# Prompt band attention looped by key block instead of by query block, in a streaming encoder step on eight cores

## The chip, the cores and the metric

The kernel runs on the 8 cores of one Trainium2 chip. Each core does the same program on its own share of the streams: 4 of the 32 prompt streams of 2048 frames, and 4 of the 32 running streams with 64 new frames each. The cores exchange nothing. The metric is the device time in microseconds of the slowest core. A profile gives every instruction of one execution on that core, and the clock that was granted to TensorE (PE), as a share of 2.4 GHz.

## What is computed

One encoder layer: RMSNorm, one input projection to 5120 columns, two mixers (a gated width-3 convolution and banded attention), sigmoid gates, an output projection, a SwiGLU FFN, and a last RMSNorm. The change touches the attention of the prompt streams:

```python
CHUNK = 64; N_HEADS = 8; HEAD_DIM = 64; BAND_CHUNKS = 8; MAX_REL = 128

def band_attend(q, k, v, q_pos, k_pos, rel_bias):
    s = jnp.einsum('bqhd,bkhd->bhqk', q.astype(jnp.float32), k.astype(jnp.float32)) * (HEAD_DIM ** -0.5)
    rel = q_pos[:, None] - k_pos[None, :]
    bias = rel_bias[:, jnp.clip(rel, -MAX_REL, MAX_REL) + MAX_REL].astype(jnp.float32)
    qc = q_pos // CHUNK
    kc = k_pos // CHUNK
    allowed = ((k_pos[None, :] >= 0) & (kc[None, :] <= qc[:, None])
               & (kc[None, :] >= qc[:, None] - BAND_CHUNKS))
    s = jnp.where(allowed[None, None], s + bias[None], NEG_INF)
    p = jax.nn.softmax(s, axis=-1)
    return jnp.einsum('bhqk,bkhd->bqhd', p, v.astype(jnp.float32)).astype(v.dtype)
```

A frame reads its own chunk of 64 and the 8 chunks before it. In blocks of 128 frames, a query block reads five key blocks, j = 0 (the oldest, of which only a part is allowed) to j = 4 (its own). The bias is one constant per head where the distance is 128 or more, which holds for j = 0, 1, 2; for j = 3 and 4 it is a table.

## The kernel before, in words

**Tiles.** A core works through 17 tiles one after the other: 16 prompt tiles of 512 frames (4 per stream; `ti` is the number of the tile in its stream) and one sample tile of 4 x 64 frames. For each tile `proj_phase`, attention, `merge_phase`, `wout_phase`, `ffn1_phase` and `ffn2_phase` follow each other. Weights come in bf16 from a DRAM scratch through a ring of four SBUF slots; SP issues those loads.

**Order.** Every engine runs its instructions in the order in which the Python code calls `P.op`; nothing is reordered. `P.op` records what a call reads and writes, and from that puts semaphore waits on the instructions of other engines (and on a recent instruction of the same engine, PE excepted).

**Attention before.** `attention_phase` makes 32 units for a prompt tile: for each of the 4 query blocks (`sub`) all 8 heads. A unit has up to five key blocks (in the first tile of a stream 1 to 4, since there is nothing before it). `run_attention` runs three parts of different units in one step i: QK and softmax of unit i, PV of unit i-1, normalization of unit i-2.
- QK (L524): one matmul of 128 query columns per key block, scores with keys on partitions and queries on columns. j = 0 to 2 go to one PSUM bank, j = 3 and 4 to another; two pairs of banks alternate.
- Softmax: ACT takes exp of j = 0 to 2 straight from PSUM with the constant bias (L540, up to 384 columns). DVE adds the bias table to j = 3 and 4 (L553, up to 256 columns, PSUM to `sS`), then ACT takes their exp (L560) into `pT`, of which there are two.
- PV (L580): one matmul per key block with `va` as weights, which holds 64 columns of values and 64 of ones, so that the output has 64 rows of results and 64 rows of the sum. j = 0 takes two matmuls of 64 columns, because half of its queries may read only half of its keys. Two output banks alternate.
- Normalization: DVE takes the reciprocal of the 64 sum rows (L594, 64x128) and multiplies (L597) into `oT`.

**After attention.** `merge_phase` multiplies zT and oT by their weights (L498); its first matmuls read zT, the next four oT. DVE then works on the results (L877, L881, L885).

## Time and profile before

| what | value |
|---|---|
| median of 2 runs | 5431.39 us (5431.37 to 5431.41) |
| the profiled execution | 5433.13 us, span of its slowest core 5431.6 us |
| spans of the 8 cores | 5418.4 to 5431.6 us, mean granted PE clock 0.881 to 0.883 |
| first tile of a stream, first QK to last | 488.74 to 544.59 us from the span's start |
| second tile, first QK to last PV | 784.88 to 845.64 us |

The busy share of an engine is an average over stages. A row of the timeline reads: start, duration of the group, engine, line and operation, output from inputs, shapes, count, and in brackets how long the engine was idle before and what ended that. The duration of a matmul runs from its issue to the end of its result, so matmuls that follow each other overlap.

### The profile page before, as it was taken

Reading aid. Unit: us, or ns where it says so; the run is one execution under the profiler, and the core shown is the slowest. Engines: PE = TensorE matmul, PEld = TensorE weight load, DVE = VectorE, ACT = ScalarE, POOL = GpSimd, SP = SyncE. Lnnn points to the kernel's source line nnn. Section 1 sums busy time; section 2 is a strip of 40 time slices with the busy share of each in tenths; the row PEclk is TensorE's granted clock in tenths of the full one; section 3 lists DMA queues with packets and bytes.
Section 4 is the critical chain, followed back from the end, with each engine's and each line's share of the span. In section 5 each row is a group of like instructions: output and inputs, shape, how many; then the busy total and the mean of one; then the engine's idle time right before and its main releaser. Section 6 shows DMA issues by size and latency. Waiting matters only on the chain.

```text
span 5431.6 us, 66314 instructions; the slowest of 8 cores (5418.4 to 5431.6 us)
## 1 busy us (share of the span) xinstructions
PE 4475.4 (82%) x23117; PEld 2190.1 (40%) x23117; DVE 2175.5 (40%) x3635; ACT 1554.4 (29%) x2911; POOL 107.2 (2%) x177
## 2 busy tenths in 40 slices
PE   0007898989897999989896989899997989898977
PEld 0003344444443444444443444444443444444455
DVE  0005334353526253443535362624435363526252
ACT  0002223241422242332412232323323242323232
POOL 1100000000000000000000000000000000000000
PEclk9998998979797979889797979798898979797978
DMA  7993342525243333425252424244352424153444
GB/s 124 127 110 103 115 153 86 172 76 166 83 147 105 130 123 121 147 101 177 76 163 81 160 82 156 92 136 148 101 167 83 165 83 167 71 164 96 144 163 136
DMA packets 159749, 679.12 MB, mean 125 GB/s; under 512 B 24732, under 2 KB 64184, under 8 KB 102736
## 3 DMA queue, kind: packets, MB, share of 16 engines
q1 hardware_dynamic: 95160, 591.47, 33.6%
q0 software_dynamic: 64144, 76.07, 7.9%
q10 hardware_dynamic: 120, 7.34, 0.5%
q8 instruction: 194, 3.18, 0.2%
q14 instruction: 131, 1.07, 0.1%
HBM read 662.73 MB, written 86.54 MB: 138 GB/s over the span
## 4 chain that ended last, share of the span: by engine, by line
PE 72%; DVE 13%; DMA 5%; issue 4%; ACT 3%; another core or an unknown queue 2%; DVEq 0%; SPq 0%; ACTq 0%; POOLq 0%
PE ps L498 47%; PE ps L509 19%; DVE rsum L594 6%; PE ps L580 3%; DMA biasT<-Sdr 3%; DVE sS L553 3%; PE ps L524 2%; DMA Sdr<-rbp 2%; DVE oT L597 1%; PE ps L482 1%; ACT junk L460 1%; DVE xnT L486 1%; ACT xn L474 1%; DVE scr L877 1%
## 5 line engine op out<-in xcount | busy, mean ns | idle before, releaser
L498 PE MATMUL ps<-xnT,wring 128*128 128x512 bf16 (+1 forms) x10880 | 2328.1, 377 | 305.5 <-DVE xnT L486 303.6
L498 PEld LDWEIGHTS ps<-xnT,wring 128*128 128x128 bf16 x10880 | 1073.5, 99 | 1549.8 <-issue 356.6
L509 PE MATMUL ps<-wring,arena 128*128 128x512 bf16 (+1 forms) x2992 | 658.7, 383 | 20.5 <-DVE xnT L486 19.3
L928 DVE TENSOR_TENSOR arena<-ps,scr 128x512 bf16<-128x512 f32 (+1 forms) x374 | 248.4, 675 | 1058.9 <-PE ps L498 804.4
L580 PE MATMUL ps<-pT,va 128*128 128x128 bf16 (+2 forms) x2784 | 418.8, 275 | 304.2 <-DVE oT L597 207.5
L460 ACT ACTIVATE junk<-xbuf 128x1024 bf16<-128x1024 f32 (+1 forms) x204 | 214.0, 1049 | 1222.3 <-DVE xbuf L948 699.8
L594 DVE RECIPROCAL rsum<-ps 64x128 f32<-64x128 f32 (+1 forms) x544 | 506.7, 932 | 17.2 <-issue 0.2
L509 PEld LDWEIGHTS ps<-wring,arena 128*128 128x128 bf16 (+1 forms) x2992 | 296.2, 99 | 376.7 <-issue 35.6
L580 PEld LDWEIGHTS ps<-pT,va 128*128 128x128 bf16 (+1 forms) x2784 | 246.3, 120 | 475.5 <-issue 422.2
L553 DVE TENSOR_TENSOR sS<-ps,biasT 128x256 f32<-128x256 f32 (+2 forms) x576 | 224.2, 391 | 510.9 <-PE ps L524 487.5
L925 ACT ACTIVATE scr<-ps 128x512 f32<-128x512 f32 (+1 forms) x374 | 213.3, 587 | 718.5 <-PE ps L498 717.9
L540 ACT ACTIVATE pT<-ps,cbias 128x384 bf16<-128x384 f32 (+3 forms) x480 | 263.6, 549 | 299.4 <-PE ps L524 297.4
L524 PE MATMUL ps<-qT,kT 64*128 64x128 bf16 (+2 forms) x2400 | 334.8, 294 | 7.6 <-ACT arena L785 5.9
L509 PE MATMUL ps<-wring,merged 128*128 128x512 bf16 (+1 forms) x1088 | 272.9, 412 | 59.5 <-DVE merged L885 59.5
L948 DVE TENSOR_TENSOR xbuf<-ps,xbuf 128x512 f32<-128x512 f32 (+1 forms) x136 | 94.1, 692 | 541.1 <-PE ps L509 541.1
L560 ACT ACTIVATE pT<-sS 128x256 bf16<-128x256 f32 (+2 forms) x576 | 226.4, 394 | 182.9 <-DVE sS L553 121.0
L524 PEld LDWEIGHTS ps<-qT,kT 64*128 64x128 bf16 (+1 forms) x2400 | 201.5, 126 | 108.8 <-issue 101.0
L785 ACT ACTIVATE arena<-ps 128x512 f32<-128x512 f32 (+1 forms) x272 | 157.4, 585 | 259.0 <-PE ps L498 258.9
L509 PEld LDWEIGHTS ps<-wring,merged 128*128 128x128 bf16 (+1 forms) x1088 | 111.9, 105 | 205.4 <-issue 106.4
L597 DVE TENSOR_TENSOR oT<-ps,rsum 64x128 bf16<-64x128 f32 (+1 forms) x544 | 154.9, 285 | 58.6 <-DVE rsum L594 2.3
L482 PE MATMUL ps<-ident,xn 128*128 128x128 bf16 (+1 forms) x1088 | 81.2, 230 | 117.8 <-ACT xn L474 117.8
L708 ACT ACTIVATE scr<-ps 128x512 f32<-128x512 f32 (+1 forms) x68 | 39.8, 586 | 456.1 <-PE ps L498 444.9
(86 smaller groups left out, 2324.3 us busy)
## 6 DMA issues: line engine op xcount, KB each, us to landing
wring<-wsc SPq DMA_DIRECT2D x442, 1024.0 KB, 5.9
wring<-wsc SPq DMA_DIRECT2D x102, 768.0 KB, 5.5
xbuf<-xp SPq DMA_DIRECT2D x16, 2048.0 KB, 12.3
yp<-xbuf POOLq DMA_DIRECT2D x64, 512.0 KB, 5.2
wsc<-w POOLq DMA_DIRECT2D x22, 512.0 KB, 107.3
wsc<-w_in POOLq DMA_DIRECT2D x7, 1024.0 KB, 87.8
wsc<-w POOLq DMA_DIRECT2D x4, 1024.0 KB, 80.2
kp<-scr POOLq DMA_DIRECT2D x16, 256.0 KB, 2.7
```

The source lines that it names most:

```text
L460: P.op("act", lambda e: e.activation(out=junk.ap(0, [[1, 1024]], pn=SUB), in_=xap, func=AF.Square, accum_out=st.ap(0, [[1, 1]], pn=SUB)), ...
L498: P.op("pe", lambda e, kc=kc: e.matmul(psf[b].ap(0, [[1, TTk]]), lhsT=wu.ap(kc, c0, 128), rhs=rhs_t.ap(kc * 512, [[1, TTk]]), start=(kc == ...
L509: P.op("pe", lambda e, i=i, kc=kc: e.matmul(psf[b].ap(0, [[1, 512]], pn=SUB), lhsT=lhs_t.ap((kc_base + kc) * 512 + sub * SUB, [[1, SUB]]), ...
L524: P.op("pe", lambda e, bank=bank, col=col, kt=kt, kcol0=kcol0, nk=nk: e.matmul(psf[bank].ap(col, [[1, NQ]], pn=nk), lhsT=kt.ap(hc * 512 + ...
L540: P.op("act", lambda e, j0=j0, nj=nj: e.activation(out=pT[pb].ap(j0 * 128, [[128, nj], [1, NQ]]), in_=psf[bankA].ap(j0 * 128, [[128, nj], ...
L553: P.op("dve", lambda e, jj=jj, nj=nj, nk=nk: e.tensor_tensor(out=sS[sb].ap(jj * 128, [[128, nj], [1, NQ]], pn=nk), in0=psf[bankB].ap(jj * ...
L560: P.op("act", lambda e, j0=j0, jj=jj, nj=nj, nk=nk: e.activation(out=pT[pb].ap(j0 * 128, [[128, nj], [1, NQ]], pn=nk), in_=sS[sb].ap(jj * ...
L580: P.op("pe", lambda e, i=i, j=j, kp0=kp0, kn=kn, q0=q0, qn=qn, vt=vt, voff=voff: e.matmul(psf[obank].ap(ocol + q0, [[1, qn]]), lhsT=vt.ap( ...
L594: P.op("dve", lambda e: e.reciprocal(out=rsum[ri].ap(0, [[1, NQ]], p0=drow, pn=64), in_=psf[obank].ap(ocol, [[1, NQ]], p0=srow, pn=64)), r ...
L597: P.op("dve", lambda e: e.tensor_tensor(out=oT.ap(hc * 512 + ocol0, [[1, NQ]], p0=drow, pn=64), in0=psf[obank].ap(ocol, [[1, NQ]], p0=drow ...
L925: P.op("act", lambda e, b=bs[cc], si=si: e.activation(out=scr[si].ap(0, [[1, TTk]]), in_=psf[b].ap(0, [[1, TTk]]), func=AF.Silu), reads=r_ ...
L928: P.op("dve", lambda e, b=bs[2 + cc], si=si, c=c: e.tensor_tensor(out=arena_bf.ap(c * 512, [[1, TTk]]), in0=psf[b].ap(0, [[1, TTk]]), in1= ...
```

## The change

It adds a function `attention_prompt` that all prompt tiles use; the sample tile keeps `attention_phase`.
- The outer loop is over the 8 heads, the inner over the key blocks that any of the tile's four query blocks reads: 8 (the four of the tile before, called -4 to -1 here, and the tile's own 0 to 3), or 4 in a stream's first tile. In one step a key block is the stationary operand once and the query blocks that read it are side by side as moving columns.
- The query blocks for which this key block is j = 3 or 4 ("high": 0, 0, 0, 1, 2, 2, 2 and 1 of them for blocks -4 to 3) go to one of two banks 2 and 3, are added to the bias table by DVE and then go through exp. The others ("low": 1, 2, 3, 3, 2, 1, 0 and 0) go to bank 4 or 5 and through exp with the constant bias. Blocks -4 to -2 have no high part. The bias table is stored with j = 4 before j = 3, so that two query blocks side by side are one add.
- PV of step i-1 comes after QK and softmax of step i. The output of a head, 512 columns, gathers in one bank (6 or 7 by the head's parity); PV is one matmul per key block, or two where j = 0 is among its columns (blocks -4 to -1).
- After the last PV of a head, one reciprocal of 64x512 and one multiply of 64x512.
- `pT` has three buffers. `crow`, the buffer of the convolution's last rows, gives way to a `scr` buffer.

```diff
...
@@ -235,7 +236,7 @@
         biasT = sbt("biasT", [128, 8, 2, 128], F32)
         cbias = sbt("cbias", [128, 8], F32)
         sS = [sbt(f"sS{i}", [128, 2, 128], F32) for i in range(2)]
-        pT = [sbt(f"pT{i}", [128, 5, 128], BF16) for i in range(2)]
+        pT = [sbt(f"pT{i}", [128, 5, 128], BF16) for i in range(3)]
         rsum = [sbt(f"rsum{i}", [128, 128], F32) for i in range(2)]
         merged = sbt("merged", [128, 8, 512], BF16)
         scr = [sbt(f"scr{i}", [128, 512], F32) for i in range(NSCR)]
@@ -250,7 +251,6 @@
         identf = sbt("identf", [128, 128], F32)
         rows = sbt("rows", [16, 1040], F32)
         cst = sbt("cst", [128, 4, 8], F32)
-        crow = sbt("crow", [8, 512], F32)
 
         psf = []
         psb = []
@@ -280,7 +280,7 @@
         r_sgb = lambda m: [r_gran[16 + 2 * m], r_gran[17 + 2 * m]]
         r_act = lambda c: [r_gran[c]]
         r_sS = [R(), R()]
-        r_pT = [R(), R()]
+        r_pT = [R(), R(), R()]
         r_rsum = [R(), R()]
         r_merged = [R() for _ in range(8)]
         r_scr = [R() for _ in range(NSCR)]
@@ -367,13 +367,13 @@
                                                       in_=bass.AP(rbp, h * RBW, [[0, 128], [1, RBW]])),
                      writes=[r_Sdr], dma=f"c{h % 4}")
             for h in range(NH):
-                for jj, j in enumerate((3, 4)):
+                for jj, j in enumerate((4, 3)):
                     off = h * 128 * RBW + 128 * (4 - j) + 127
                     P.op("sp", lambda e, h=h, jj=jj, off=off: e.dma_start(
                         out=biasT.ap((h * 2 + jj) * 128, [[1, 128]]),
                         in_=bass.AP(Sdr, off, [[RBW - 1, 128], [1, 128]])),
                         reads=[r_Sdr], writes=[r_bias], dma=f"c{(h * 2 + jj) % 4}")
-            P.op("dve", lambda e: e.memset(biasT.ap(128, [[256, 8], [1, 64]], p0=64, pn=64), MASKV),
+            P.op("dve", lambda e: e.memset(biasT.ap(0, [[256, 8], [1, 64]], p0=64, pn=64), MASKV),
                  writes=[r_bias])
 
         cvi = 0
@@ -544,16 +544,14 @@
             high = [j for j in js if j >= 3]
             if not high:
                 return
-            if all(nks[j] == 128 for j in high):
-                groups = [(high[0], len(high), 128)]
-            else:
-                groups = [(j, 1, nks[j]) for j in high]
+            groups = [(j, 1, nks[j]) for j in high]
             for (j0, nj, nk) in groups:
                 jj = j0 - 3
-                P.op("dve", lambda e, jj=jj, nj=nj, nk=nk: e.tensor_tensor(
+                assert nj == 1
+                P.op("dve", lambda e, jj=jj, nj=nj, nk=nk, j0=j0: e.tensor_tensor(
                     out=sS[sb].ap(jj * 128, [[128, nj], [1, NQ]], pn=nk),
                     in0=psf[bankB].ap(jj * 128, [[128, nj], [1, NQ]], pn=nk),
-                    in1=biasT.ap((h * 2 + jj) * 128, [[128, nj], [1, NQ]], pn=nk), op=ALU.add),
+                    in1=biasT.ap((h * 2 + (4 - j0)) * 128, [[128, nj], [1, NQ]], pn=nk), op=ALU.add),
                     reads=r_S[sb] + [r_bias], writes=[r_sS[sb]])
             for (j0, nj, nk) in groups:
                 jj = j0 - 3
@@ -764,15 +762,17 @@
                                 out=psf[bcs].ap(c2 * 128, [[1, 128]], pn=ncs), in_=cst.ap(c2 * 8, [[1, ncs]]),
                                 identity=identf.ap(0, [[1, 128]])),
                                 reads=[r_cst, r_const], writes=r_bank[bcs])
-                        P.op("dve", lambda e, bcs=bcs, ncs=ncs: e.tensor_copy(out=crow.ap(0, [[1, 512]], pn=ncs),
-                                                                              in_=psf[bcs].ap(0, [[1, 512]], pn=ncs)),
-                             reads=r_bank[bcs], writes=[r_crow])
+                        sic = next_scr()
+                        P.op("dve", lambda e, bcs=bcs, ncs=ncs, sic=sic: e.tensor_copy(
+                            out=scr[sic].ap(0, [[1, 512]], pn=ncs), in_=psf[bcs].ap(0, [[1, 512]], pn=ncs)),
+                            reads=r_bank[bcs], writes=[r_scr[sic]])
                         if prompt:
                             d_ap = bass.AP(convp, g["seq"] * 2 * CD, [[CD, 2], [1, CD]])
                         else:
                             d_ap = bass.AP(convs, 0, [[CD, 8], [1, CD]])
-                        P.op("pool", lambda e, d_ap=d_ap, ncs=ncs: e.dma_start(out=d_ap, in_=crow.ap(0, [[1, 512]], pn=ncs)),
-                             reads=[r_crow], dma="cs", is_out=True)
+                        P.op("pool", lambda e, d_ap=d_ap, ncs=ncs, sic=sic: e.dma_start(
+                            out=d_ap, in_=scr[sic].ap(0, [[1, 512]], pn=ncs)),
+                            reads=[r_scr[sic]], dma="cs", is_out=True)
             for gi in range(4):
                 wu = take_unit(f"g{gi}")
                 for mm_ in range(4):
@@ -786,6 +786,110 @@
                                                                      in_=psf[b].ap(0, [[1, TTk]]), func=AF.Sigmoid),
                          reads=r_bank[b], writes=rr)
                 done_unit()
+
+        def attention_prompt(t):
+            g = tile_geom(t)
+            ti = g["ti"]
+            cur, prev = ti % 2, (ti - 1) % 2
+            qb0 = ti * 4
+            kblocks = []
+            for kbg in range(max(0, qb0 - 4), qb0 + 4):
+                s_lo = max(kbg, qb0) - qb0
+                s_hi = min(kbg + 4, qb0 + 3) - qb0
+                st_ = cur if kbg >= qb0 else prev
+                subs = list(range(s_lo, s_hi + 1))
+                js = [kbg - (qb0 + sb_) + 4 for sb_ in subs]
+                nh = sum(1 for j in js if j >= 3)
+                kblocks.append(dict(kbg=kbg, set=st_, kb=kbg % 4, s_lo=s_lo, n=len(subs), nh=nh, js=js))
+            Hb, Lb, Ob = (2, 3), (4, 5), (6, 7)
+            steps = [(h, kbi) for h in range(NH) for kbi in range(len(kblocks))]
+            nsteps = len(steps)
+            info = [None] * nsteps
+            cnt = {"H": 0, "L": 0, "p": 0, "s": 0}
+
+            def do_qk_softmax(i):
+                h, kbi = steps[i]
+                kbk = kblocks[kbi]
+                hp, hc = h % 2, h // 2
+                st_, kb, s_lo, n, nh = kbk["set"], kbk["kb"], kbk["s_lo"], kbk["n"], kbk["nh"]
+                nl = n - nh
+                pb = cnt["p"] % 3
+                cnt["p"] += 1
+                lhs = kT[st_].ap(hc * 512 + kb * 128, [[1, 128]], p0=hp * 64, pn=64)
+                kres = r_kT[st_][hc]
+                if nh:
+                    hb = Hb[cnt["H"] % 2]
+                    cnt["H"] += 1
+                    si = cnt["s"] % 2
+                    cnt["s"] += 1
+                    P.op("pe", lambda e: e.matmul(psf[hb].ap(0, [[1, nh * 128]]), lhsT=lhs,
+                                                  rhs=qT.ap(hc * 512 + s_lo * 128, [[1, nh * 128]], p0=hp * 64, pn=64),
+                                                  start=True, stop=True),
+                         reads=[kres, r_qT[hc]], writes=r_bank[hb])
+                    jfirst = kbk["js"][0]
+                    boff = (h * 2 + (4 - jfirst)) * 128
+                    P.op("dve", lambda e: e.tensor_tensor(out=sS[si].ap(0, [[1, nh * 128]]),
+                                                          in0=psf[hb].ap(0, [[1, nh * 128]]),
+                                                          in1=biasT.ap(boff, [[1, nh * 128]]), op=ALU.add),
+                         reads=r_bank[hb] + [r_bias], writes=[r_sS[si]])
+                    P.op("act", lambda e: e.activation(out=pT[pb].ap(0, [[1, nh * 128]]),
+                                                       in_=sS[si].ap(0, [[1, nh * 128]]), func=AF.Exp),
+                         reads=[r_sS[si]], writes=[r_pT[pb]])
+                if nl:
+                    lb = Lb[cnt["L"] % 2]
+                    cnt["L"] += 1
+                    P.op("pe", lambda e: e.matmul(psf[lb].ap(0, [[1, nl * 128]]), lhsT=lhs,
+                                                  rhs=qT.ap(hc * 512 + (s_lo + nh) * 128, [[1, nl * 128]], p0=hp * 64, pn=64),
+                                                  start=True, stop=True),
+                         reads=[kres, r_qT[hc]], writes=r_bank[lb])
+                    P.op("act", lambda e: e.activation(out=pT[pb].ap(nh * 128, [[1, nl * 128]]),
+                                                       in_=psf[lb].ap(0, [[1, nl * 128]]), func=AF.Exp,
+                                                       bias=cbias.ap(h, [[1, 1]])),
+                         reads=r_bank[lb] + [r_const], writes=[r_pT[pb]])
+                info[i] = pb
+
+            def do_pv(i):
+                h, kbi = steps[i]
+                kbk = kblocks[kbi]
+                hp, hc = h % 2, h // 2
+                st_, kb, s_lo, n = kbk["set"], kbk["kb"], kbk["s_lo"], kbk["n"]
+                pb = info[i]
+                ob = Ob[h % 2]
+                vres = r_va[st_][kb]
+                voff = kb * 768 + hc * 192 + hp * 64
+                first, last = (kbi == 0), (kbi == len(kblocks) - 1)
+                q0 = s_lo * 128
+                if kbk["js"][-1] == 0:
+                    mms = [(0, 128, 0, n * 128 - 64), (64, 64, n * 128 - 64, 64)]
+                else:
+                    mms = [(0, 128, 0, n * 128)]
+                for mi, (kp0, kn, c0, cn) in enumerate(mms):
+                    P.op("pe", lambda e, kp0=kp0, kn=kn, c0=c0, cn=cn, mi=mi: e.matmul(
+                        psf[ob].ap(q0 + c0, [[1, cn]]),
+                        lhsT=va[st_].ap(voff, [[1, 128]], p0=kp0, pn=kn),
+                        rhs=pT[pb].ap(c0, [[1, cn]], p0=kp0, pn=kn),
+                        start=(first and mi == 0), stop=(last and mi == len(mms) - 1), skip_group_check=True),
+                        reads=[vres, r_pT[pb]], writes=r_bank[ob])
+                if last:
+                    ri = next_scr()
+                    srow = 64 if hp == 0 else 0
+                    drow = 0 if hp == 0 else 64
+                    rs = scr[ri]
+                    P.op("dve", lambda e: e.reciprocal(out=rs.ap(0, [[1, 512]], p0=drow, pn=64),
+                                                       in_=psf[ob].ap(0, [[1, 512]], p0=srow, pn=64)),
+                         reads=r_bank[ob], writes=[r_scr[ri]])
+                    P.op("dve", lambda e: e.tensor_tensor(out=oT.ap(hc * 512, [[1, 512]], p0=drow, pn=64),
+                                                          in0=psf[ob].ap(0, [[1, 512]], p0=drow, pn=64),
+                                                          in1=rs.ap(0, [[1, 512]], p0=drow, pn=64), op=ALU.mult),
+                         reads=r_bank[ob] + [r_scr[ri]], writes=r_oT[hc])
+
+            state["nb"] = 2
+            for i in range(nsteps + 1):
+                if i < nsteps:
+                    do_qk_softmax(i)
+                if i >= 1:
+                    do_pv(i - 1)
+            state["nb"] = 8
 
         def attention_phase(t):
             g = tile_geom(t)
@@ -987,7 +1091,10 @@
             if t + 1 < NT and dbg >= 2:
                 load_x(t + 1)
             if dbg >= 3:
-                attention_phase(t)
+                if tiles[t][0] == "p" and DBG_NEWATT:
+                    attention_prompt(t)
+                else:
+                    attention_phase(t)
 
             if dbg >= 4:
                 merge_phase(t)
```

How the order changes, on PE, for one head of a stream's second tile. `ps` are PSUM banks. Before, two units (each one head and one query block); QK is L524, PV is L580:

```order
L524 MATMUL ps<-qT,kT 128x128 x5
L580 MATMUL ps<-pT,va 128x64 x2
L580 MATMUL ps<-pT,va 128x128 x4
L524 MATMUL ps<-qT,kT 128x128 x5
L580 MATMUL ps<-pT,va 128x64 x2
L580 MATMUL ps<-pT,va 128x128 x4
```

Now, from QK of key block -1 to PV of block 2 of one head (L825 is QK of the high part, L841 QK of the low part, L867 PV):

```order
L825 MATMUL ps3<-qT,kT0 128x128
L841 MATMUL ps5<-qT,kT0 128x384
L867 MATMUL ps7<-pT0,va0 128x320
L867 MATMUL ps7<-pT0,va0 128x64
L825 MATMUL ps2<-qT,kT1 128x256
L841 MATMUL ps4<-qT,kT1 128x256
L867 MATMUL ps7<-pT1,va0 128x448
L867 MATMUL ps7<-pT1,va0 128x64
L825 MATMUL ps3<-qT,kT1 128x256
L841 MATMUL ps5<-qT,kT1 128x128
L867 MATMUL ps7<-pT2,va1 128x512
L825 MATMUL ps2<-qT,kT1 128x256
```

Where eleven matmuls of two groups alternated, one or two wide ones of QK now alternate with one or two of PV.

On DVE, at the same place, before:

```order
L597 TENSOR_TENSOR oT<-ps7,rsum1 64x128
L553 TENSOR_TENSOR sS0<-ps3,biasT 128x256
L594 RECIPROCAL rsum0<-ps6 64x128
L597 TENSOR_TENSOR oT<-ps6,rsum0 64x128
L553 TENSOR_TENSOR sS1<-ps5,biasT 128x256
```

and now, one head and the first add of the next (L831 is the bias add, L878 and L881 the normalization):

```order
L831 TENSOR_TENSOR sS0<-ps2,biasT 128x128
L831 TENSOR_TENSOR sS1<-ps3,biasT 128x256
L831 TENSOR_TENSOR sS0<-ps2,biasT 128x256
L831 TENSOR_TENSOR sS1<-ps3,biasT 128x256
L831 TENSOR_TENSOR sS0<-ps2,biasT 128x128
L878 RECIPROCAL scr2<-ps6 64x512
L881 TENSOR_TENSOR oT<-ps6,scr2 64x512
L831 TENSOR_TENSOR sS1<-ps3,biasT 128x128
```

The adds, which alternated with short reciprocals, now stand together between two long ones.

## Rows read from the trace of the kernel before

**Rows 1.** The page, busy us, share of the span and instructions by engine.

```profile
PE 4475.4 (82%) x23117; PEld 2190.1 (40%) x23117; DVE 2175.5 (40%) x3635; ACT 1554.4 (29%) x2911; POOL 107.2 (2%) x177
```

**Rows 2.** Windows, attention of tile 2: us; busy PE, PEld, DVE, ACT, POOL; PEclk, DMA.

```profile
784.90:846.30 61.40, 47.96 (x353) 30.82 (x353) 51.54 (x93) 33.76 (x66) 0.00 (x0) 0.54 0.16 52
```

**Rows 3.** Groups of the whole run by shape: count, busy us, mean ns, idle before.

```profile
L594 DVE RECIPROCAL rsum<-ps 64x128 f32<-64x128 f32 x512 | 489.0, 955 | 16.2 <-issue 0.2
...
L540 ACT ACTIVATE pT<-ps,cbias 128x384 bf16<-128x384 f32 x384 | 223.3, 582 | 265.3 <-PE ps L524 264.9
...
L553 DVE TENSOR_TENSOR sS<-ps,biasT 128x256 f32<-128x256 f32 x480 | 201.2, 421 | 391.6 <-PE ps L524 377.0 <-issue 1.5 <-ACT pT L540 0.5
L560 ACT ACTIVATE pT<-sS 128x256 bf16<-128x256 f32 x480 | 200.4, 418 | 132.2 <-DVE sS L553 80.9 <-PE ps L580 13.3 <-ACT pT L540 1.7
...
L597 DVE TENSOR_TENSOR oT<-ps,rsum 64x128 bf16<-64x128 f32 x512 | 147.8, 289 | 55.2 <-DVE rsum L594 2.3
...
L877 DVE TENSOR_TENSOR scr<-ps,arena 128x512 f32<-128x512 f32 x128 | 87.8, 686 | 8.9 <-PE ps L498 7.8 <-issue 0.2
...
L594 DVE RECIPROCAL rsum<-ps 64x64 f32<-64x64 f32 x32 | 17.8, 555 | 1.0
...
L540 ACT ACTIVATE pT<-ps,cbias 128x128 bf16<-128x128 f32 x32 | 11.8, 369 | 7.0 <-PE ps L524 5.9
...
L560 ACT ACTIVATE pT<-sS 128x128 bf16<-128x128 f32 x32 | 9.5, 309 | 30.7 <-DVE sS L553 23.3 <-PE ps L580 7.3
...
L553 DVE TENSOR_TENSOR sS<-ps,biasT 128x128 f32<-128x128 f32 x32 | 8.8, 284 | 112.7 <-PE ps L524 107.7 <-PE ps L580 4.5 <-issue 0.2
```

**Rows 4.** Timeline of all engines in the steady part of tile 2's attention.

```profile
799.93 0.29 DVE L597 TENSOR_TENSOR oT<-ps,rsum 64x128 bf16<-64x128 f32 x1
...
800.48 0.92 PE L580 MATMUL ps<-pT,va 128*128 128x64 bf16 x6 [0.40 <-DVE oT L597]
...
801.33 0.71 PE L524 MATMUL ps<-qT,kT 64*128 64x128 bf16 x5
...
802.14 0.58 ACT L540 ACTIVATE pT<-ps,cbias 128x384 bf16<-128x384 f32 x1 [0.87 <-PE ps L524]
802.15 0.43 DVE L553 TENSOR_TENSOR sS<-ps,biasT 128x256 f32<-128x256 f32 x1
...
802.61 0.95 DVE L594 RECIPROCAL rsum<-ps 64x128 f32<-64x128 f32 x1
802.82 0.42 ACT L560 ACTIVATE pT<-sS 128x256 bf16<-128x256 f32 x1
...
803.66 0.29 DVE L597 TENSOR_TENSOR oT<-ps,rsum 64x128 bf16<-64x128 f32 x1
```

**Rows 5.** Timeline, first QK, first PV, first matmul on oT, of tiles 1 and 2.

```profile
488.74 0.23 PE L524 MATMUL ps<-qT,kT 64*128 64x128 bf16 x1
...
547.34 1.87 PE L498 MATMUL ps<-oT,wring 128*128 128x512 bf16 x4 [0.47 <-DVE oT L597]
...
784.88 0.52 PE L524 MATMUL ps<-qT,kT 64*128 64x128 bf16 x10
...
787.63 0.42 ACT L560 ACTIVATE pT<-sS 128x256 bf16<-128x256 f32 x1
...
788.20 0.65 PE L580 MATMUL ps<-pT,va 128*128 128x64 bf16 x6 [2.79 <-ACT pT L560]
...
848.40 1.86 PE L498 MATMUL ps<-oT,wring 128*128 128x512 bf16 x4
```

**Rows 6.** Timeline, tile 1, units of one key block each.

```profile
495.03 0.29 DVE L553 TENSOR_TENSOR sS<-ps,biasT 128x128 f32<-128x128 f32 x1
...
495.33 0.26 PE L580 MATMUL ps<-pT,va 128*128 128x128 bf16 x1 [1.18 <-DVE sS L553]
...
495.52 0.31 ACT L560 ACTIVATE pT<-sS 128x128 bf16<-128x128 f32 x1 [1.45 <-DVE sS L553]
495.53 0.28 PE L524 MATMUL ps<-qT,kT 64*128 64x128 bf16 x1
```

More of the change, by code:

```diff
@@ L32 @@
 DBG_PIPE = int(_os.environ.get('PIPE', '1'))
+DBG_NEWATT = int(_os.environ.get('NEWATT', '1'))
 class Res:
```

## The prediction

> **What bounds the kernel now.** I read the page's busy shares first [rows 1]: PE is busy for 82% of the span, DVE for 40%, so outside attention this kernel waits for matmuls. The change touches only the attention of the 16 prompt tiles, so I then cut that stage out of the trace [rows 2]: in the second tile of a sequence DVE is busy for 51.5 of 61.4 us, PE (whose busy time holds its pipeline latency) for 48.0 at a granted clock of 0.54, so mostly at the lower of its two levels (1.2 GHz), ACT for 33.8. The reciprocals are the largest item [rows 3]: 512 of 955 ns. The timeline of the steady units [rows 4] shows what limits the stage. From the end of one DVE multiply (800.22) the PV matmuls start after 0.26 us, the next QK 0.85 later, they last 0.71, the bias add starts 0.11 after their end, lasts 0.43, then come the reciprocal (0.95) and the multiply, which ends at 803.95: 3.73 us for two units, 1.87 each. DVE is in this loop, but PE's two groups are too, and nothing in it waits for an exp. From the first QK to the first matmul that reads oT, a tile with a previous tile takes 848.40 - 784.88 = 63.5 us, the first tile of a sequence 547.34 - 488.74 = 58.6 [rows 5].
>
> **What the change does to the counts.** Per head and tile (with a previous tile) 20 QK matmuls become 11 and 24 PV become 12, with the same columns; four reciprocals of 128 become one of 512. For the first, PE was not waited for by its count alone, so fewer instructions are worth only what the loop lets through. For the second: 64 elements cost 555 ns and 128 cost 955 [rows 3], so 6.25 ns each; one of 512 is 0.955 + 384 x 0.00625 = 3.36 us. If instead the four simply add, it is 3.82; I take 3.36, since two widths show the slope, and keep 3.82 as the upper end. The multiply of 512 is taken as 0.69 (128x512 from PSUM, [rows 3]). The pair costs 4.05 us where the four pairs cost 4.98.
>
 The trace disagrees: by that rate 128 elements alone would take more than the 955 ns measured.
>
> **What it does to the order.** DVE takes its instructions in order. Before, each add waits behind one 0.95 us reciprocal; now the five adds of a head (key blocks -1 to 3, counted from the tile's first) all stand between one 3.36 us reciprocal and the next. PE issues QK of step i+1 and then PV of step i, so only two steps are in flight, and the last PV of a head must follow its last add, exp and QK one after another. The three steps without an add (blocks -4 to -2) run under the reciprocal, and cost nothing: three exps of 0.37 to 0.58 and some 1000 columns of matmul against 4.05 us of cover.
>
> Prices of the hops: PE end to DVE or ACT 0.10 [rows 4]; DVE end to ACT 0.20 (495.32 to 495.52) [rows 6]; between two exps that write the same pT 0.10 (802.72 to 802.82) [rows 4]; ACT end to PE 0.15 (788.05 to 788.20) [rows 5]; DVE end to PE 0.26 [rows 4]. Matmuls at the clock of [rows 2]: 0.107 us per 128 columns (five take 0.71, one 0.28 [rows 4, 6]), turning from PV to QK 0.09 more (495.33 to 495.53 is 0.20 for 128 columns [rows 6]).
>
> One head of a tile with a previous tile, from DVE free to DVE free, on the path that ends last (exps and adds from [rows 3]):
> - block -1: add 0.28, hop 0.20, exp 0.31, gap 0.10, exp of 384 0.58, hop 0.15: 1.62
> - PV of 448+64 columns, then the turn: 0.43 by columns alone, 0.75 with what [rows 4] shows above its columns (0.85 for 640, so 0.32); two matmuls, not six, so I take 0.70: 2.32
> - block 1: QK of 256 0.40, hop 0.10, add 0.42, hop 0.20, exp 0.42, gap 0.10, exp of 128 0.37, hop 0.15: 4.48
> - PV of 384 and the turn 0.41: 4.89
> - block 3: QK 0.29, hop 0.10, add 0.28, hop 0.20, exp 0.31, hop 0.15: 6.22
> - last PV 0.27, hop 0.10: 6.59
> - reciprocal 3.36, gap 0.10, multiply 0.69, gap 0.04: 10.78
>
> Blocks 0 and 2 run beside this (exps of block 0 end at 2.5, with 256 columns halfway between the rows of 128 and 384, before PE gets to its PV at 2.6; the add of block 2 is done by 4.1). Eight heads are 86.2. Ahead of them stands a lead-in: before, the first PV came 3.3 us after the first QK [rows 5]; here two more steps follow it before the first add is due: 4.0. With the last hop the stage is 90.4 us against 63.5: **+26.9 us, in 12 tiles +323**.
>
> In the first tile of a sequence (four blocks, all with adds) the adds of blocks 1 and 2 are ready when DVE comes free: add 0.42, hop 0.20, exp 0.42, gap 0.10, exp 0.37, hop 0.15, PV 0.41, QK 0.39 with its hop, add 0.28, hop 0.20, exp 0.31, hop 0.15, PV and hop 0.37, and the same 4.19 at the end: 7.96. Eight are 63.7, with a lead-in of 2.5 and the hop 66.4 against 58.6: **+7.8, in 4 tiles +31**.
>
> The rest: convp rows now go through scr instead of crow, the same DVE copy and DMA, five times in the program, zero (the copy is 2x512 under the gate matmuls that follow; without that cover it is one 0.69 us copy each). The sample tile already had one add per block; zero. After the last head PE waits some 4 us for oT; the merge may run cold for longer: 0 to 1.2 us per tile, since DVE leads there; I take zero and keep 19 us for the range. Sum: 5433 (the profiled execution, 2 us over the median) + 354 = 5787, less 2 for the median, 5785; I say **5780**.
>
> **Rivals.**
> - *PE at full clock in the new stage.* At the higher level the first six PV last 0.65, not 0.92 [rows 4, 5]. My path would lose 0.37 on the first PV, 0.12 and 0.21 on block 1, 0.12 on block 3 and the last PV: 0.8 per head, 0.3 in the first tiles. 96 x 0.8 + 32 x 0.3 = 87: 5695. For it: dense PE work for three steps under each reciprocal. Against it: the same columns now lie in 10.8 instead of 7.9 us per head, and the stage was already at 0.54. 10%.
> - *The reciprocal costs 3.82.* 128 x 0.46 = 59: 5840. 5%.
> - *DVE's work decides, not the chain: faster.* This is the other side: if the adds' waits were hidden, a head would cost DVE's busy time, 1.82 of adds, 4.05 and 0.3 of gaps, 6.2 us (5.9 in first tiles). The stages would take 53.6 and 49.7 us: 12 x 9.9 + 4 x 8.9 = 154 less, 5280. It needs some 4.6 us of waits per head to vanish; the point of break-even is a head of 7.4. For it: DVE is the busiest and gets 7 instead of 12 instructions per head. Against it: DVE's order has nothing to run while it waits for the chain, because the next head's adds stand behind the reciprocal. 3%. The Trainium skill (same page, The TRN2 errata) speaks for this side: a fixed cost is paid per instruction, so one large tile beats many small. [rows 3] agree (155 ns of fixed cost per reciprocal), and it is in my 3.36.
> - *The chain is much shorter than its hops add up to.* With a head of 8.6 the time is +2%. The chain part would have to be 4.4, not 6.6; only matmul prices are that soft, and they give 0.8. 5%.
>
> **The numbers.** Forecast 77%, the rivals as given. The range takes in full clock with slightly shorter hops (5680) and the dear reciprocal or the cold merge with 0.1 to 0.2 us more per head (5850). About 2% is what can be told from no change: faster 0.03, within 2% 0.05, slower 0.92.
>
> **What would show it.** One 64x512 reciprocal near 3.36 us; DVE at about 60% in the stage with 4 to 5 us of waits per head, named PE and standing at adds and reciprocals; heads 10.8 us apart (8.0 in first tiles); a stage of 90 us; clock near 0.5; no change outside. A head near 6 to 7 us, or a stage whose adds slip in ahead of the reciprocal, would prove me wrong; so would a PE busy without pause.

## The result, and the profile after

The changed kernel takes 5753 us (five executions, 5749 to 5756) against 5432 us: ratio 1.058, 95% interval 1.054 to 1.062, slower. Some executions of every kernel here run with a lower granted clock on the cores of one die, or of both, and take longer; all times and rows below are of executions, or in `e2_lag2`, `e4_fill` and `e5_lnexp` of cores, without that. The profiled execution took 5753.57 us, 320 more than the 5433.13 of the one before.

The page of the changed kernel, busy us by engine, then groups by line (count, busy, mean ns, idle before). They answer to [rows 1] and [rows 3].

```profile
PE 4485.4 (78%) x20781; PEld 1968.5 (34%) x20781; DVE 2068.5 (36%) x2963; ACT 1597.8 (28%) x3199; POOL 107.2 (2%) x177
...
L867 PE MATMUL ps<-pT,va 64*128 64x64 bf16 (+8 forms) x1280 | 428.0, 355 | 554.9 <-ACT pT L845 487.0
...
L831 DVE TENSOR_TENSOR sS<-ps,biasT 128x256 f32<-128x256 f32 (+1 forms) x608 | 216.5, 371 | 877.5 <-PE ps L825 513.0
L878 DVE RECIPROCAL scr<-ps 64x512 f32<-64x512 f32 x128 | 429.4, 3355 | 98.4 <-PE ps L867 97.3
...
L835 ACT ACTIVATE pT<-sS 128x256 bf16<-128x256 f32 (+1 forms) x608 | 228.0, 375 | 586.2 <-DVE sS L831 521.2
L845 ACT ACTIVATE pT<-ps,cbias 128x128 bf16<-128x128 f32 (+2 forms) x640 | 296.9, 466 | 106.3 <-PE ps L841 63.0
```

PE runs 2336 matmuls fewer than before and DVE 672 instructions fewer. DVE's busy time fell by 107 us, PE's hardly moved, and the kernel is 320 us longer. The reciprocal of 512 columns costs 3355 ns, the value that the slope of [rows 3] gave. Idle time now stands before the adds (877 us over the whole run) and before PV, where it is put down to the exps (487 us).

The ends of the stage, PE's timeline (as [rows 5]): the first QK and the first matmul on oT, of tile 1 and of tile 2.

```profile
493.99 0.28 PE L825 MATMUL ps<-qT,kT 64*128 64x256 bf16 x1
...
560.00 0.58 PE L498 MATMUL ps<-oT,wring 128*128 128x512 bf16 x1 [2.78 <-DVE oT L881]
...
797.98 0.34 PE L841 MATMUL ps<-qT,kT 64*128 64x128 bf16 x2
...
885.29 1.01 PE L498 MATMUL ps<-oT,wring 128*128 128x512 bf16 x2 [2.75 <-DVE oT L881]
```

The first tile takes 560.00 - 493.99 = 66.0 us (before 58.6), the second 885.29 - 797.98 = 87.3 (before 63.5). 4 x 7.4 + 12 x 23.8 = 315. Measured in the same way on all 16 prompt tiles the stages take 1311.5 us against 1004.3, so 307 of the 320 us are in this stage. Another 12 lie in the stretches between the stages. They do not come from a colder merge: in the 20 us behind the stage of tile 2 the granted clock is 0.84 in both kernels. What they are is open.

One head of tile 2, the slowest of the tile, all engines, from one reciprocal to the next (L831 add, L835 exp of the high part, L845 exp of the low part, L867 PV, L825 and L841 QK, L878 and L881 normalization). It answers to [rows 4].

```profile
818.49 3.35 DVE L878 RECIPROCAL scr<-ps 64x512 f32<-64x512 f32 x1 [0.97 <-PE ps L867]
...
821.95 0.69 DVE L881 TENSOR_TENSOR oT<-ps,scr 64x512 bf16<-64x512 f32 x1
822.67 0.62 DVE L831 TENSOR_TENSOR sS<-ps,biasT 128x128 f32<-128x128 f32 x2
823.06 0.31 ACT L835 ACTIVATE pT<-sS 128x128 bf16<-128x128 f32 x1 [3.02 <-DVE sS L831]
823.46 0.58 ACT L845 ACTIVATE pT<-ps,cbias 128x384 bf16<-128x384 f32 x1
...
824.18 0.70 PE L867 MATMUL ps<-pT,va 128*128 128x448 bf16 x2 [2.98 <-ACT pT L845]
...
824.65 0.39 PE L825 MATMUL ps<-qT,kT 64*128 64x256 bf16 x1
...
825.15 0.42 DVE L831 TENSOR_TENSOR sS<-ps,biasT 128x256 f32<-128x256 f32 x1 [1.85 <-PE ps L841]
...
825.67 0.42 ACT L835 ACTIVATE pT<-sS 128x256 bf16<-128x256 f32 x1 [0.76 <-DVE sS L831]
...
826.18 0.37 ACT L845 ACTIVATE pT<-ps,cbias 128x128 bf16<-128x128 f32 x1
...
826.69 0.48 PE L867 MATMUL ps<-pT,va 128*128 128x384 bf16 x1 [0.67 <-ACT pT L845]
...
827.10 0.28 PE L825 MATMUL ps<-qT,kT 64*128 64x128 bf16 x1
...
827.91 0.29 DVE L831 TENSOR_TENSOR sS<-ps,biasT 128x128 f32<-128x128 f32 x1 [1.36 <-PE ps L867]
828.35 0.31 ACT L835 ACTIVATE pT<-sS 128x128 bf16<-128x128 f32 x1 [1.29 <-DVE sS L831]
...
828.80 0.26 PE L867 MATMUL ps<-pT,va 128*128 128x128 bf16 x1 [0.87 <-ACT pT L835]
...
829.17 3.36 DVE L878 RECIPROCAL scr<-ps 64x512 f32<-64x512 f32 x1 [0.97 <-PE ps L867]
```

Read down the starts. The reciprocal and multiply hold DVE from 818.49 to 822.64. Only then comes the first add (822.67), and behind it the chain goes from engine to engine: exp, exp (823.46, 0.58), PV 824.18, QK 824.65, add 825.15, exp, exp, PV 826.69, QK 827.10, add 827.91, exp 828.35, PV 828.80, and the next reciprocal at 829.17. Each of these starts only when the one before it has ended, or, for the QKs, when PE's queue has got past the PV before it. The window of this head, columns as in [rows 2]:

```profile
818.49:829.17 10.68, 6.04 (x24) 1.73 (x23) 5.81 (x7) 4.49 (x11) 0.00 (x0) 0.50 0.00 1
```

No engine is busy for more than 6.0 of 10.68 us, PE at 0.50 of its clock. The eight reciprocals of the tile follow each other at 10.2 to 10.7 us, 10.4 in the mean.

### The profile page after: what moved, and what is told of

Same layout as the page of the kernel before. It is cut to its first block, busy times and chain, and to the rows that moved or that the text cites. A ratio compares the mean times of both kernels' runs of the same rounds, so it can differ in the third digit from the quotient of the medians.

```text
span 5752.0 us, 62561 instructions; the slowest of 8 cores (5744.8 to 5752.0 us)
## 1 busy us (share of the span) xinstructions
PE 4485.4 (78%) x20781; PEld 1968.5 (34%) x20781; DVE 2068.5 (36%) x2963; ACT 1597.8 (28%) x3199; POOL 107.2 (2%) x177
## 4 chain that ended last, share of the span: by engine, by line
PE 67%; DVE 13%; ACT 6%; DMA 5%; issue 5%; another core or an unknown queue 2%; DVEq 0%; ACTq 0%; SPq 0%; POOLq 0%
PE ps L498 44%; PE ps L509 18%; DVE scr L878 7%; PE ps L867 3%; DMA biasT<-Sdr 3%; ACT pT L835 2%; DVE sS L831 2%; ACT pT L845 2%; DMA Sdr<-rbp 2%; PE ps L482 1%; PE ps L825 1%; ACT junk L460 1%; DVE xnT L486 1%; ACT xn L474 1%
## 5 line engine op out<-in xcount | busy, mean ns | idle before, releaser
L867 PE MATMUL ps<-pT,va 64*128 64x64 bf16 (+8 forms) x1280 | 428.0, 355 | 554.9 <-ACT pT L845 487.0
L831 DVE TENSOR_TENSOR sS<-ps,biasT 128x256 f32<-128x256 f32 (+1 forms) x608 | 216.5, 371 | 877.5 <-PE ps L825 513.0
L878 DVE RECIPROCAL scr<-ps 64x512 f32<-64x512 f32 x128 | 429.4, 3355 | 98.4 <-PE ps L867 97.3
L867 PEld LDWEIGHTS ps<-pT,va 128*128 128x128 bf16 (+1 forms) x1280 | 132.0, 103 | 893.0 <-issue 872.3
L835 ACT ACTIVATE pT<-sS 128x256 bf16<-128x256 f32 (+1 forms) x608 | 228.0, 375 | 586.2 <-DVE sS L831 521.2
L845 ACT ACTIVATE pT<-ps,cbias 128x128 bf16<-128x128 f32 (+2 forms) x640 | 296.9, 466 | 106.3 <-PE ps L841 63.0
L841 PE MATMUL ps<-qT,kT 64*128 64x128 bf16 (+2 forms) x640 | 246.3, 388 | 3.7 <-ACT arena L785 3.7
L825 PE MATMUL ps<-qT,kT 64*128 64x256 bf16 (+1 forms) x608 | 211.8, 348 | 0.5 <-ACT arena L785 0.5
L498 PE MATMUL ps<-oT,wring 128*128 128x512 bf16 (+1 forms) x544 | 154.9, 413 | 38.0 <-DVE oT L881 37.7
L498 PE MATMUL ps<-zT,wring 128*128 128x512 bf16 (+1 forms) x544 | 163.9, 432 | 9.1 <-DVE oT L881 9.0
```

The lines of the kernel that those rows point to most:

```text
L498: P.op("pe", lambda e, kc=kc: e.matmul(psf[b].ap(0, [[1, TTk]]), lhsT=wu.ap(kc, c0, 128), rhs=rhs_t.ap(kc * 512, [[1, TTk]]), start=(kc == ...
L825: P.op("pe", lambda e: e.matmul(psf[hb].ap(0, [[1, nh * 128]]), lhsT=lhs, rhs=qT.ap(hc * 512 + s_lo * 128, [[1, nh * 128]], p0=hp * 64, pn ...
L831: P.op("dve", lambda e: e.tensor_tensor(out=sS[si].ap(0, [[1, nh * 128]]), in0=psf[hb].ap(0, [[1, nh * 128]]), in1=biasT.ap(boff, [[1, nh ...
L835: P.op("act", lambda e: e.activation(out=pT[pb].ap(0, [[1, nh * 128]]), in_=sS[si].ap(0, [[1, nh * 128]]), func=AF.Exp), reads=[r_sS[si]], ...
L841: P.op("pe", lambda e: e.matmul(psf[lb].ap(0, [[1, nl * 128]]), lhsT=lhs, rhs=qT.ap(hc * 512 + (s_lo + nh) * 128, [[1, nl * 128]], p0=hp * ...
L845: P.op("act", lambda e: e.activation(out=pT[pb].ap(nh * 128, [[1, nl * 128]]), in_=psf[lb].ap(0, [[1, nl * 128]]), func=AF.Exp, bias=cbias ...
```

## The experiments

All are made from the changed kernel (`after`), but for `e9_wide_recip`, which starts from the kernel before. Lines left out of an edit are marked "...". Their ratios are to runs of the kernel before on the same chip. The chain is the walk from engine to engine read above. The order theory is the prediction's: since DVE keeps its order and only two steps are in flight, nothing runs beside the chain, and the reciprocal and the chain add up. The clock theory: the loss is TensorE at its lower level. The cover theory: the reciprocal is hidden, only the chain is longer.

### PV two steps behind

```diff
-            for i in range(nsteps + 1):
+            for i in range(nsteps + 2):
...
-                if i >= 1:
-                    do_pv(i - 1)
+                if i >= 2:
+                    do_pv(i - 2)
```

> The changed kernel with PV two steps behind QK instead of one (three steps in flight; all three pT buffers in use), nothing else. Order theory (DVE runs in order, the head's five adds stand between two long reciprocals, and with only two steps in flight the chain QK, add, exp, PV is walked nearly serially): QKs of blocks -1, 0 and 1 are then already done when DVE comes free, so the part of a head from DVE free to the reciprocal falls from 6.3 to about 5.0 us in the later tiles and from 3.7 to about 2.0 in the first tiles. Sum 12 x (8 x 1.3) + 4 x (8 x 1.7) = 180 us less: about 5570 (5540 to 5620). Clock theory (the loss is TensorE running at its lower level): nothing that raises the clock is changed, under 30 us less.

Measured: 5592 us (one execution), 161 less. DVE's timeline of one head, tile 2:

```profile
807.37 3.36 DVE L879 RECIPROCAL scr<-ps 64x512 f32<-64x512 f32 x1 [0.97 <-PE ps L868]
810.83 0.68 DVE L882 TENSOR_TENSOR oT<-ps,scr 64x512 bf16<-64x512 f32 x1
811.44 0.60 DVE L832 TENSOR_TENSOR sS<-ps,biasT 128x128 f32<-128x128 f32 x2
812.47 0.42 DVE L832 TENSOR_TENSOR sS<-ps,biasT 128x256 f32<-128x256 f32 x1 [0.43 <-PE ps L826]
814.34 0.42 DVE L832 TENSOR_TENSOR sS<-ps,biasT 128x256 f32<-128x256 f32 x1 [1.44 <-PE ps L826]
815.10 0.29 DVE L832 TENSOR_TENSOR sS<-ps,biasT 128x128 f32<-128x128 f32 x1 [0.34 <-PE ps L826]
816.49 3.35 DVE L879 RECIPROCAL scr<-ps 64x512 f32<-64x512 f32 x1 [1.10 <-PE ps L868]
```

From DVE free (811.44) to the next reciprocal are 5.05 us; in the changed kernel they are 6.50 in the head shown and 6.13 to 6.33 in the others of the tile. The add of block 1 now starts 1.0 us behind that point (812.47) where it started 2.5 us behind it (825.15 - 822.67), as the order theory had it. The heads are 9.2 us apart in the mean instead of 10.4.

### Reciprocal of 128 columns

```diff
...
-e.reciprocal(out=rs.ap(0, [[1, 512]], ...), in_=psf[ob].ap(0, [[1, 512]], ...))
+e.reciprocal(out=rs.ap(0, [[1, 128]], ...), in_=psf[ob].ap(0, [[1, 128]], ...))
```

> The changed kernel with the reciprocal taken of 128 of a head's 512 sum columns only (0.96 us instead of 3.36); the multiply reads old values for the other 384, so this part of the computation is left out. Order theory: the reciprocal is wholly exposed, since no add of the next head can pass it, so each head is 2.4 us shorter, 128 x 2.4 = 307 us less: about 5450 (5440 to 5490, the upper end if the three steps without an add then become visible). Cover theory (the reciprocal lies under the three steps without an add, and the loss is the longer chain alone): the 12 later tiles would gain little, only the 4 first tiles 32 x 2.4 = 77: about 5675. Clock theory: under 30 us less.

Measured: 5429 us (one execution), 324 less, a little more than the order theory's range. All engines, one head of tile 2 (rows between are left out), and a window of 50 us of the same stage:

```profile
813.93 0.95 DVE L878 RECIPROCAL scr<-ps 64x128 f32<-64x128 f32 x1 [0.92 <-PE ps L867]
...
814.99 0.69 DVE L881 TENSOR_TENSOR oT<-ps,scr 64x512 bf16<-64x512 f32 x1
...
815.72 0.29 DVE L831 TENSOR_TENSOR sS<-ps,biasT 128x128 f32<-128x128 f32 x1
...
822.02 0.96 DVE L878 RECIPROCAL scr<-ps 64x128 f32<-64x128 f32 x1 [0.92 <-PE ps L867]
```

```profile
800.00:850.00 50.00, 38.59 (x138) 11.27 (x137) 21.36 (x43) 26.22 (x63) 0.00 (x0) 0.50 0.00 1
```

The head is 8.09 us, and the heads of the tile are 8.01 apart in the mean, 2.4 less than 10.4. That is what was taken out of the reciprocal, so it was bare. The 16 stages together are 304 us shorter; the other 20 us lie outside them. The steps without an add hardly show even now: the add of block 0 is no longer ready when DVE comes free, but from there to the next reciprocal it is 6.30 us (815.72 to 822.02), no more than in the changed kernel. The cover theory falls. So does the clock theory: nearly all of the loss is gone and the granted clock is still 0.50.

### Filler matmuls in PE's waits

```diff
...
+            def filler(k):
+                for _ in range(k):
+                    P.op("pe", ... matmul(psf[0] 128x512, lhsT=zT, rhs=zT) ...)
...
+                    filler({4: 6, 6: 2, 0: 2}.get(kbi, 0))
```

> The changed kernel with extra 128x512 matmuls (zT by zT into the idle PSUM bank 0, read by nobody) placed in PE's waits: in the later tiles six before the PV of block -1, two before that of block 1, two before that of block 3; in first tiles two, two and four. They keep PE busy so that its granted clock can rise. Clock theory: with the clock near 1.0 in the stage most of the 320 us come back: under 5600. Order theory: PE is not what a head waits for; at full clock a head is at best 0.8 us shorter (0.3 in first tiles), 87 us less, and the extra matmuls give some of it back: 5670 to 5780, and the heads stay 9.6 us or more apart.

Measured: 5767 us (one execution), 14 more. Windows of the same 50 us of tile 2's stage, the changed kernel and then this one:

```profile
815.00:865.00 50.00, 29.33 (x111) 8.68 (x110) 28.60 (x35) 21.01 (x52) 0.00 (x0) 0.50 0.00 1
```

```profile
815.00:865.00 50.00, 42.76 (x161) 12.92 (x161) 27.80 (x33) 20.55 (x52) 0.00 (x0) 0.69 0.00 1
```

PE is busy for 42.8 instead of 29.3 us and the granted clock rose from 0.50 to 0.69, but the eight reciprocals of the tile still follow each other at 9.9 to 10.8 us, 10.4 in the mean as before. Over all later tiles the mean is 10.3 instead of 10.4, over the first tiles 8.1 instead of 7.8. The run speaks against the clock theory, but it is weaker evidence than `e3_recip128`: the clock did not reach 1.0, and the fillers stand in PE's queue themselves. That the gain of faster matmuls (at most 0.8 us a head in the prediction) and the price of the fillers cancel is my reading; no run took them apart.

### The reciprocal on ACT

```diff
...
-P.op("dve", ... reciprocal(out=rs, in_=psf[ob]) ...)
+P.op("act", ... activation(out=rs, in_=psf[ob], func=AF.Ln) ...)
+P.op("act", ... activation(out=rs, in_=rs, func=AF.Exp, scale=-1.0) ...)
```

> The changed kernel with the reciprocal moved from DVE to ACT as exp(-ln(x)), two ACT instructions of 64x512 (estimated from ACT's 0.58 for 128x384 and 0.60 for 128x512 at 0.6 us each). Order theory: the part from the last PV to the multiply falls from 3.46 to some 1.5 us; in the later tiles the exps of blocks -3 and -2 now queue behind these two, so a head becomes about 9.4 us instead of 10.4; in first tiles about 6.0 instead of 7.8. Sum 96 x 1.0 + 32 x 1.8 = 154 less: about 5600 (5560 to 5650). Clock theory: under 30 us less.

Measured: spans of single cores of 5561 to 5570 us, against 5745 to 5752 in the changed kernel: 183 less. DVE's 3.36 us became 0.59 and 0.63 us on ACT.

### The long reciprocal alone

This one starts from the kernel before. Units are made for one head after the other instead of one query block after the other, and the normalization stands directly behind its PV instead of one step later.

```diff
-run_attention(ul)
+ul.sort(key=lambda u: (u["h"], u["osub"]))
+run_heads(ul)      # in short: QK and softmax of unit i, then PV of unit i-1 into bank 6 + h % 2, columns of its query block
+                   # behind the head's last PV: one 64x512 reciprocal, one 64x512 multiply
```

> The kernel before (units of one head and one query block, 128-column QK and PV matmuls) with one part of the change alone: units ordered by head, the four outputs of a head in one bank, and one 64x512 reciprocal and multiply per head, issued behind the PV of the head's last unit; PV one unit behind QK. Order theory: the loss comes from the long reciprocal between the adds, not from the loop over key blocks: per head 4.2 us of normalization plus a chain of about 5.1 us (two adds ready, PV, QK of the last unit, add, exp, PV), 9.3 us against four units of 1.9 before; in 12 tiles 8 x 1.65 = 13 us more each, in first tiles some 10 more: about 5630 (5560 to 5680). Key-block theory (the wide steps with 2 in flight are what costs, the reciprocal is hidden by the next head's first units): 5380 to 5460.

Measured: 5650 us (5649 to 5665), ratio 1.035 (1.025 to 1.045): 190 us by the ratio, 218 against the 5432 of above. DVE, one head of tile 2:

```profile
827.37 3.36 DVE L670 RECIPROCAL scr<-ps 64x512 f32<-64x512 f32 x1 [0.45 <-PE ps L580]
830.84 0.68 DVE L673 TENSOR_TENSOR oT<-ps,scr 64x512 bf16<-64x512 f32 x1
831.44 0.74 DVE L553 TENSOR_TENSOR sS<-ps,biasT 128x256 f32<-128x256 f32 x2
...
836.62 3.35 DVE L670 RECIPROCAL scr<-ps 64x512 f32<-64x512 f32 x1 [0.38 <-PE ps L580]
```

9.25 us from reciprocal to reciprocal, where four units took 7.6: with the old small matmuls, the batching brings some 60 to 70% of the loss. The new order of the units and the missing step before the normalization came with it, and no run took them out again, so "batching" here means the three together.

### The loop over key blocks alone

The counterpart: batching undone, loop kept.

```diff
+QB = (0, 1, 6, 7)      # one output bank per query block
...
+for x, j in enumerate(kbk["js"]):          # PV in matmuls of 128 columns
+    ... psf[QB[s_lo + x]] ...
...
+if kbk["kbg"] >= qb0:                      # own block done: 64x128 reciprocal and multiply
```

> The changed kernel with the batched normalization undone alone: the loop stays over key blocks, PV one step behind QK, but PV writes one bank per query block (0, 1, 6, 7) in matmuls of 128 columns, and each query block gets its own 64x128 reciprocal and multiply right behind the PV of its last key block, so that short reciprocals stand between the adds. Order theory: DVE's work grows from 5.9 to 7.6 us a head, but less of the chain is bare: later tiles about 10.1 instead of 10.4 (at the head's start the adds of blocks -1, 0 and 1 still walk QK, add, two exps and PV one after another), first tiles 7.3 instead of 7.8: 5753 - 45 = 5710 (5650 to 5760). If batching the reciprocal were the whole loss, and the loop over key blocks free, it would return to about 5430.

Measured: 5596 us (5593 to 5601), ratio 1.029 (1.024 to 1.033): 158 less than the changed kernel, more than three times what I expected and below my range. DVE, one head of tile 2, from first add to first add:

```profile
815.52 0.29 DVE L831 TENSOR_TENSOR sS<-ps,biasT 128x128 f32<-128x128 f32 x1
816.40 0.42 DVE L831 TENSOR_TENSOR sS<-ps,biasT 128x256 f32<-128x256 f32 x1 [0.59 <-ACT pT L835]
818.11 0.43 DVE L831 TENSOR_TENSOR sS<-ps,biasT 128x256 f32<-128x256 f32 x1 [1.29 <-PE ps L841]
818.57 0.96 DVE L880 RECIPROCAL rsum<-ps 64x128 f32<-64x128 f32 x1
...
819.84 0.40 DVE L831 TENSOR_TENSOR sS<-ps,biasT 128x256 f32<-128x256 f32 x1
...
824.63 0.29 DVE L831 TENSOR_TENSOR sS<-ps,biasT 128x128 f32<-128x128 f32 x1
```

This head is 9.11 us, and the heads of the tile 9.2 in the mean, not 10.1. From 818.11 on DVE does not wait: add, reciprocal, multiply, four times. The bare part is the start: the adds of blocks -1, 0 and 1 lie 0.88 and 1.71 us apart. I had put 2.5 us of waits on top of 7.6 us of DVE; the brackets show 1.9 us of waits, and 7.2 us are left for the work with its gaps. Against the changed kernel this run takes back the batching alone (with PV in matmuls of 128 columns), so within the new loop the batching costs 158 us.

With PV two steps behind as well:

> As e10_split with PV two steps behind QK. Order theory: the head's start is now covered and DVE's own 7.6 us is the bound: later tiles 7.6 to 8.6, first 7.3: 5753 - 246 = 5500 (5430 to 5590), so about the time of the kernel before, whose units need 1.9 x 4 = 7.6 a head.

Measured: 5604 us (two executions, 5602 and 5607), ratio 1.031: no gain over `e10_split`. I expected 5500, with a range that ended at 5590. The heads of tile 2 are 9.0 us apart in the mean against 9.2: the adds go ahead, so the last three short pairs stand together at the end, 1.4 us each, and the next head's adds wait behind them all. The 16 stages are together 28 us shorter than in `e10_split`, but the stretches between them are 13 to 23 us longer by the core, which no run explains. A further step in flight, worth 161 us in `e2_lag2`, brings next to nothing where DVE's queue is filled by its own work.

### Both remedies, and more

`e6_lag2_lnexp` joins `e2_lag2` and `e5_lnexp`.

> The changed kernel with both remedies: PV two steps behind QK and the reciprocal on ACT as exp(-ln(x)). Order theory: the two savings (170 and 187 us, of the undisturbed cores) attack different parts of a head, so they should add, and a little more, since DVE never blocks: head of about 7.0 us in later tiles, 4.8 in first: 5753 - 96 x 3.4 - 32 x 3.0 = 5330 (5270 to 5420). If ACT becomes the bound (its exps 4.3 us a head, plus 1.2 and gaps, some 6.3) the head stops near 7 to 7.5.

Measured: 5387 us (5385 to 5389), ratio 0.987 (0.980 to 0.994). It is 366 less than the changed kernel, where the two alone gave 161 and 183 (344): they add up, and a little more.

`e7_lag3` changes these lines of `e6_lag2_lnexp`: a fourth `pT`, a third bank each for the high and the low part, one step more in flight, and a resource of its own for the low part of `pT`, so that its exp does not wait for that of the high part.

```diff
-pb = cnt["p"] % 3
+pb = cnt["p"] % 4
...
-Hb, Lb, Ob = (2, 3), (4, 5), (6, 7)
+Hb, Lb, Ob = (2, 3, 0), (4, 5, 1), (6, 7)
...
-reads=r_bank[lb] + [r_const], writes=[r_pT[pb]])
+reads=r_bank[lb] + [r_const], writes=[r_pL[pb]])
...
-do_pv(i - 2)
+do_pv(i - 3)
```

> As e6_lag2_lnexp with PV three steps behind QK, four pT buffers, three PSUM banks each for the high and the low part (banks 0 and 1 are idle in this stage), and no wait between the two exps of a step. Order theory: waits nearly gone, ACT's own work of 5.6 to 6.3 us a head is the bound in later tiles, 4.0 to 4.4 in first: 5230 (5180 to 5320), faster than the kernel before.

Measured: 5316 us (5312 to 5317), ratio 0.974 (0.967 to 0.981): faster than both kernels. Two heads of tile 2, window, columns as in [rows 2]:

```profile
814.50:829.10 14.60, 12.45 (x48) 3.82 (x46) 4.81 (x12) 10.47 (x26) 0.00 (x0) 0.50 0.00 1
```

7.3 us a head, one more than expected: not ACT (10.5 of 14.6 us) but PE, busy for 12.5 of 14.6, is now nearest to the bound, at 0.50 of its clock. Here a higher clock could matter; no run tried it. Nor did one tell apart the four pieces that together bring 71 us over `e6_lag2_lnexp`. But the whole loss is gone at the same clock of 0.50, which once more speaks against the clock theory.

`e8_alt` is `e7_lag3` with the reciprocals of the even heads back on DVE.

> As e7_lag3, but the reciprocal of even heads stays on DVE (3.36 us) and that of odd heads is exp(-ln(x)) on ACT. If ACT is the bound of e7_lag3, its load falls by 0.6 us a head and this is up to 70 us faster (5160 to 5230). If a long reciprocal on DVE still exposes the chain even with three steps in flight, it is 50 to 150 us slower than e7_lag3.

Measured: 5416 us (two executions within 1 us), ratio 0.993 (0.986 to 1.001), 99 more than `e7_lag3`. DVE, an odd head (reciprocal on ACT) from its first add to that of the next, and an even one:

```profile
808.28 0.60 DVE L833 TENSOR_TENSOR sS<-ps,biasT 128x128 f32<-128x128 f32 x2
...
815.49 0.62 DVE L833 TENSOR_TENSOR sS<-ps,biasT 128x128 f32<-128x128 f32 x2
...
820.32 3.36 DVE L881 RECIPROCAL scr<-ps 64x512 f32<-64x512 f32 x1 [2.07 <-PE ps L869]
823.79 0.68 DVE L891 TENSOR_TENSOR oT<-ps,scr 64x512 bf16<-64x512 f32 x1
824.40 0.60 DVE L833 TENSOR_TENSOR sS<-ps,biasT 128x128 f32<-128x128 f32 x2
```

7.21 us for the odd head, 8.91 for the even one: even with three steps in flight a long reciprocal on DVE costs 1.7 us more than the two instructions on ACT.

## Why the prediction was right

- *Counts and prices.* Right. One reciprocal 3355 ns (3.36), multiply 0.69, exps and adds as in [rows 3]. The rival of the 3.82 us reciprocal falls, and so does the rate of eight cycles per element.
- *The chain.* Right in its order, 4% too long. From the first add of a head to its reciprocal the later tiles take 6.32 us in the mean (heads 2 to 8), against 6.59 added up from hops. The PV of block -1 took 0.47 us to the next QK, not 0.70: what [rows 4] showed above its columns was the price of six matmuls, and two wide ones pay their columns and 0.04. The hop from DVE to ACT was 0.10 to 0.15, not 0.20. So the PV of block 1 started 4.02 us in, not 4.48. In the head shown above the add of block 3 makes up for most of this: it came 0.81 us after its QK (827.10 to 827.91), where I had 0.39, and the head ends at 6.50. That is rare: in the 96 heads of the later tiles this distance is 0.46 in the median, and above 0.6 in four. In the head shown nothing that the add depends on ends so late in the trace (its exp and add before it are done by 827.06), so what holds it is open.
- *The stage.* 87.3 against 90.4 us, 66.0 against 66.4. Seven distances of 10.4 in the mean instead of 10.8 make 2.7 us of the first difference, a lead-in of 10.1 to the first reciprocal instead of 10.6 the rest. In tile 1 the distances are 7.86, against 7.96. The stages are 307 us longer, against 354; the merge, which I took at nothing, did not run colder.
- *The clock rival.* The stage stayed at 0.50, so it did not come about. `e3_recip128` and `e7_lag3` take the loss back at 0.50, and in `e4_fill` a clock of 0.69 shortens a later tile's head by 0.15 us; what the full level would give was not measured.
- *The faster side.* DVE's work alone would need 6.2 us a head; with three steps in flight and the reciprocal off DVE the kernel got to 7.3, where PE is the busiest.
- *What I put too simply.* I blamed the long reciprocal and the two steps in flight together. The runs separate them: the batching costs 190 to 220 us in the old loop (`e9_wide_recip`, with the two things that came with it) and 158 in the new one (`after` against `e10_split`), the key-block loop alone 163 (`e10_split` over the kernel before), and both together 320. The loop is not free, as its narrow start of a head, with one step in flight at a time, shows even under short reciprocals. With the loop in place I had given the batching 45 us, less than a third of what it costs, and for `e10_split` and `e11_split_lag2` the way of adding up missed: the first came out below my range, the second above it. The theory names the cause of the loss; its sums did not hold for these two variants.

Left open: how much a higher clock would give back in `e7_lag3`.

## What to carry to other kernels

Merging small instructions of an engine into one long one saves its fixed cost (155 ns here, three times per head) and blocks its queue for the whole length: look at what stands behind it and whether that starts a chain. With fewer and wider steps, ask again how many must be in flight, and which buffers (here PSUM banks that lay idle) can hold them; the same extra step brought 161 us in one variant and nothing in another. When all engines are under 60% busy and each row waits for the row above it, no engine's work is worth cutting that isn't on the chain.
